# A two-block transformer step on one core: TensorE's expert passes in a row in place of a loop

### What is the reference?

```python
def expert_block(args):
    e, x_b = args
    gu = x_b @ w_gu[e] + b_gu[e]                       # 1024 -> 2048
    gate = jnp.minimum(gu[..., ::2], SWIGLU_LIMIT)
    up = jnp.clip(gu[..., 1::2], -SWIGLU_LIMIT, SWIGLU_LIMIT)
    return ((up + 1.0) * (gate * jax.nn.sigmoid(SWIGLU_ALPHA * gate))) @ w_dn[e] + b_dn[e]
...
yb = lax.map(expert_block, (block_exp, xb)).reshape(n_slots, D)
y = jnp.zeros((T + 1, D), yb.dtype).at[slot_tok].add(yb * slot_g[:, None])[:T]
```

### Which lines change?

On PE the loop over three laps becomes a loop in Python, so that the thirty passes are written out one after another, and every number that PE waits for is a constant. The branch of the two helpers that made these numbers from `lap` goes. SP, ACT and DVE keep their loops, and the arithmetic, the order of PE's matmuls and the buffers stay as they are.

```diff
         def block_at(E, i, j):
-            if isinstance(E, int):
-                return (E + i) * EXPERT_BLOCKS + j
-            return (FIRST + i) * EXPERT_BLOCKS + j
-
-        def loaded_by(E, i, j, lap, extra):
+            return (E + i) * EXPERT_BLOCKS + j
+
+        def loaded_by(E, i, j, extra):
             g = EXPERTS * EXPERT_BLOCKS + j if extra else block_at(E, i, j)
...
-            if isinstance(E, int):
-                return s, done
-            return s, lap * (each * (GROUP * EXPERT_BLOCKS // SLOT_COUNT)) + done
+            return s, done
...
-                with pe.Fori(0, WIDES) as K:
+                for K in range(WIDES):
                     for i in range(GROUP):
-                        expert(K * GROUP + FIRST, i, i == WIDE, i == WIDE + 1, i == WIDE - 1, lap=K)
+                        expert(K * GROUP + FIRST, i, i == WIDE, i == WIDE + 1, i == WIDE - 1)
```

More of the change, by code:

```diff
@@ L1277, in turns_placed, with expert @@
                     mm(ps[0:96, 4, 5 * TURNS:6 * TURNS], C("pick"), TO[:, :], start=True, stop=True).then_inc(pe_step, 1)
-                def expert(E, i, wide=False, after=False, ahead=False, extra=False, lap=0):
+                def expert(E, i, wide=False, after=False, ahead=False, extra=False):
                     first = isinstance(E, int) and E + i == 0
@@ L1294, in products @@
                             for k, half in pairs:
-                                slot, loads = loaded_by(E, i, block + 2 * kq + half, lap, extra)
+                                slot, loads = loaded_by(E, i, block + 2 * kq + half, extra)
                                 if k == 0:
```

### Where does the old version spend its time?

How to read it: one execution, slowest core, us unless ns; L and a number is a source line. 1 busy time by engine, 2 the same in 40 slices (tenths; PEclk the granted TensorE clock), 3 DMA queues, 4 the chain that set the end, 5 groups by cost and what they waited for, 6 DMA issues and landing times.

```text
span 2719.5 us, 41048 instructions
## 1 busy us (share of the span) xinstructions
PE 2630.4 (97%) x17415; PEld 1698.9 (62%) x17415; DVE 739.9 (27%) x1653; ACT 442.0 (16%) x852; POOL 11.5 (0%) x24
## 2 busy tenths in 40 slices
PE   9999999999999999999999998799998999989997
PEld 7777877777778877787778887433433334333432
DVE  1002610010006400035467665322222221212123
ACT  0001310010004200024332224111111110111111
POOL 0000000000000000000000000000000000000000
PEclk9999999999999999999999999799999999999999
DMA  8545154454445344462300104699999999999994
GB/s 290 180 154 199 66 203 153 153 195 148 153 154 200 130 151 153 154 242 99 117 25 4 49 4 172 253 420 420 420 419 415 420 420 414 392 415 420 420 391 187
DMA packets 91908, 637.41 MB, mean 234 GB/s; under 512 B 10664, under 2 KB 10664, under 8 KB 18304
## 3 DMA queue, kind: packets, MB, share of 16 engines
q1 hardware_dynamic: 90000, 628.62, 58.9%
q0 software_dynamic: 1744, 6.43, 1.0%
HBM read 632.38 MB, written 2.62 MB: 233 GB/s over the span
## 4 chain that ended last, share of the span: by engine, by line
PE 57%; issue 40%; DVE 2%; ACT 1%; DMA 0%; DVEq 0%; POOLq 0%; POOL 0%; SPq 0%
PE ps L657 22%; PE ps L668 11%; PE ps L864 6%; PE ps L755 4%; PE ps L815 2%; PE ps L1113 1%; PE ps L1124 1%; PE ps L1129 1%; PE ps L727 1%; PE ps L635 1%; PE ps L900 1%; PE ps L911 1%; PE ps L1025 0%; PE ps L1061 0%; PE ps L737 0%
## 5 line engine op out<-in xcount | busy, mean ns | idle before, releaser
L657 PE MATMUL ps<-X,ring 128*128 128x256 f32 x2816 | 617.9, 380 | 7.2 <-DMA ring<-weights 6.6
L657 PEld LDWEIGHTS ps<-X,ring 128*128 128x128 f32 x2816 | 536.1, 191 | 96.4 <-issue 25.3
L1300 PE MATMUL ps<-arena 128*64 128x512 f32 (+1 forms) x1224 | 352.0, 602 | 10.0 <-issue 10.0
L1300 PE MATMUL ps<-ring,arena 128*64 128x512 f32 (+1 forms) x1248 | 335.3, 596 | 1.3 <-ACT arena L1756 1.3
L668 PE MATMUL ps<-ring,arena 128*128 128x512 f32 x704 | 308.6, 592 | 0.0
L1838 DVE TENSOR_TENSOR arena<-ps,arena 128x512 f32<-128x512 f32 x44 | 30.4, 692 | 820.4 <-PE ps L657 813.0
L1300 PEld LDWEIGHTS ps<-arena 128*64 128x64 f32 (+1 forms) x1224 | 123.6, 145 | 178.5 <-issue 173.8
L668 PEld LDWEIGHTS ps<-ring,arena 128*128 128x128 f32 x704 | 133.8, 190 | 151.3 <-issue 149.2
L1300 PEld LDWEIGHTS ps<-ring,arena 128*64 128x64 f32 (+1 forms) x1248 | 110.0, 140 | 178.8 <-issue 175.2
L864 PE MATMUL ps<-arena,ring 128*128 128x256 f32 x784 | 173.0, 380 | 0.0
L864 PEld LDWEIGHTS ps<-arena,ring 128*128 128x128 f32 x784 | 147.7, 190 | 25.0 <-issue 5.6
(11 more groups left out here) (477 smaller groups left out, 2472.7 us busy)
## 6 DMA issues: line engine op xcount, KB each, us to landing
ring<-weights SPq DMA_DIRECT2D x366, 1024.0 KB, 6.9
arena<-weights SPq DMA_DIRECT2D x153, 1024.0 KB, 16.6
con<-weights SPq DMA_DIRECT2D x25, 1024.0 KB, 16.2
vec<-weights SPq DMA_DIRECT2D x25, 1024.0 KB, 15.6
vec<-weights SPq DMA_DIRECT2D x25, 512.0 KB, 13.8
con<-weights SPq DMA_DIRECT2D x25, 512.0 KB, 15.6
con<-consts SPq DMA_DIRECT2D x1, 1872.5 KB, 13.8
vec<-vectors SPq DMA_DIRECT2D x1, 1671.5 KB, 16.8
```

Of the source, the lines that this page charges most:

```text
L657: last = mm(dst[:, f, :], w[:, k, f * P:(f + 1) * P], X[:, k, :], start=(k == 0), stop=(k == KD - 1))
L1300: last = mm(put(half), stationary(4 * kq + k), part[:, at:at + 512], start=False, stop=(kq == 1 and k == 3))
```

### How fast was the old version?

| what | value |
|---|---|
| time, median of 3 runs | 2717.43 us (2715.28 to 2719.22) |
| the profiled execution's own time | 2721.32 us |
| its span in the trace | 2719.5 us |
| PE busy | 2630.4 us (97%) |
| DVE busy, ACT busy | 739.9 us (27%), 442.0 us (16%) |
| mean granted clock | 0.989 |
| read from HBM | 632.38 MB, 233 GB/s over the span |
| PE, product matmuls of the experts (L1300), four groups | 352.0 + 335.3 + 137.4 + 113.6 us busy |

### What was expected?

PE was taken to set the end, with the DMA almost matched; removing idle time and half-clock matmuls at both edges, 6.86 + 7.16 + 2.24 + 2.59 = 18.9 us, gave 2717.4 less 18.9 = 2698.5 us, range 2694 to 2709 us.

### Did it help?

The kernel needs nearly the same time, 0.18% less.

| | before | after |
|---|---|---|
| time, median of 20 runs each | 2719.22 us (2715.28 to 2724.39) | 2714.70 us (2709.42 to 2720.00) |
| ratio after / before | | 0.9982, 95% interval 0.9976 to 0.9988 |
| span of the profiled execution | 2719.5 us | 2713.0 us |
| PE busy | 2630.4 us | 2631.6 us |

The change makes the kernel faster by 0.18%, 4.5 us (3.3 to 6.5 us by the interval), and not by the 18.9 us that were predicted. The two profiled executions differ by a little more, 6.5 us, as the one before lay 2.1 us above its median. All of this lies inside the expert stage: pass 2 starts at 1791.71 us before and at 1791.81 us after, and from the start of the last pass to the end of the span it is 45.0 us in both (2719.5 - 2674.49 and 2713.0 - 2668.02).

A forecast was written before the change was run, and what follows sets the result against it.

The forecast's parts named there:

- the idle time at the loop's two back edges: PE in the expert stage: stands idle 6.86 and 7.16 us at the two jumps, which the change removes.
- the matmuls at half clock behind it: Seventeen PE matmuls after each jump run at clock 0.50, costing 2.24 and 2.59 us more than at full clock.
- the fetching of code after the jump: At both back edges on PE: the idle time was read as fetching the code of the loop's start.
- PE never waits for a weight block: Expert stage before the change: PE busy nearly all the time, almost matched with the DMA, and the later one.
- a few us: End of the expert stage: PE moved up by 19 us nears the last landing and may wait for weights.
- the DMA's 395 GB/s in the stretch 2300 to 2400 us: Weight stream: held back by full slots, against 419 GB/s behind the first edge; an earlier PE frees slots earlier.
- the back edges that DVE and ACT keep: Their loops stay; PE has a first product of about 7 us before needing them, so little should show.
- The rival: PE's straight code stalls more often: both stalls stay, one more of 9.4 us comes, 2727 us; slower by over 0.2%: 0.04.

### Why the prediction missed: right about the edges, wrong about the weights

**The edges cost 10% more than predicted.** A pass is PE's work for one expert, on 12 blocks of weights that the DMA brings into 15 slots; a lap is ten passes, one of them wide (128 tokens in place of 64), and was one turn of the loop. The prediction took the idle time at the loop's two back edges (6.86 and 7.16 us) and the matmuls at half clock behind it (2.24 and 2.59 us), 18.9 us in all, for the stall that goes. By the starts of passes it was 10.05 and 10.71 us, 20.8 us. The granted clock stood at 0.50 (1.2 GHz) from 2095 to 2100 us, after PE had been idle for 6.9 of 7.7 us; with the idle time gone it stays at 1.00. The prediction read the stall as the fetching of code after the jump. The traces fit this: in the 20 us around the first edge three packets came through the queue named "instruction" (q8), one of them during the longer idle time, and none came there after the change; how much of the stall is the fetch itself is not shown. The change also made the numbers that PE waits for into constants, but that is not what paid: away from the edges, with these numbers made from the loop's register, passes 13 to 16 took 26.86 to 26.93 us, and the straight code took 26.86 us for a pass without a wait for weights. That the stall is the jump's agrees with the Trainium skill, "Runtime: NRT & Kernel Launch", section "Instruction fetch mechanics": a taken branch to a page outside the window has to fetch that page before execution can go on, and prefetch is sequential. In the trace the straight code crosses both places without idle time.

**The step that failed: "PE never waits for a weight block", carried over to the kernel after the change.** It was all but true of the kernel before (0.4 us in pass 7), and it was read as if the weights had room for all of the 18.9 us, with "a few us" at risk at the very end. But the stage has two needs per lap of ten passes that lie close together. PE needs 295.8 us (measured with the straight code and an eighth less weight traffic). The weights need 120 blocks x 1.0486 MB / 420 GB/s = 299.6 us, an estimate from the rate that the DMA held in the traces. Before the change PE's lap was 306.1 us with the stalls in it, and PE was the later. Without them it is the weights' turn, and the lap comes to 302.95 us: the 299.6 us of the stream, and about 3 us in which the stream is held up by full slots (407 GB/s in place of 420 over 100 us). Removing 10 us from the slower of two streams can win, lap after lap, only what it lies above the other. Here it was at most 6.5 us (306.1 - 299.6), and 3.1 us were won (306.1 - 302.95).

**Why the stream was not seen as a limit.** The prediction took the DMA's 395 GB/s in the stretch 2300 to 2400 us as room: an earlier PE would free slots earlier. The room is real but lies behind the wide pass, when PE spends 50.5 us on 12 blocks and the 15 slots fill. The need is in the narrow passes ahead of the next wide one: seven of them take PE 26.86 us each and the DMA 29.96 us, so PE gains about 3 us per pass on the stream. In the wide pass the stream gets 20.5 us ahead (50.5 - 29.96). The nine narrow passes of a lap need 269.6 us of the stream and 245.3 us of PE (295.8 - 50.5), so they spend 24.3 us. They spend 3.8 us more than the wide pass gives, and with the 3.1 us of rate lost to full slots this is 6.9 us per lap; 7.0 and 7.3 us of waits were measured. The stall at the loop's edge had been refilling the stream's lead by 10 us in the middle. Without it PE runs out in passes 15 to 17 and 25 to 27, which lasted 89.9 and 90.2 us after the change where they lasted 82.9 us before.

**Main cause of the measured outcome, shown on the chip.** The kernel gains only 4.5 us because the stream of weights, and no longer PE, sets the pace of a lap once the stalls are gone. Of the 20.8 us that the loop's edges cost, 14.3 us came back as waits for weights. With 7 of 8 columns of each block loaded the same change was worth 19.1 us (2719.12 to 2700.07 us), while the looped kernel did not care about the lighter load (2719.12 against 2720.66 us, ratio 0.9998 with an interval of 0.9988 to 1.0007). And 17.2 us of useless matmuls put where the loop's edges had been, with the full load, cost 2.9 us of the stage by the traces, while 16.0 us of them in the wide passes cost 13.0 us. So two thirds of the time at the edges were free before they were removed.

**Other engines' loops.** The prediction expected little from the back edges that DVE and ACT keep. This held: with 7 of 8 columns of each block loaded, the straight code has no pass longer than 26.87 us behind an edge, though DVE, ACT and SP still loop.

**The end of the kernel.** The prediction put "a few us" at risk in a wait for the last blocks. With the change the DMA falls silent between 2670 and 2680 us and PE's matmuls end between 2690 and 2700 us, so PE is still behind the weights there. The loss was in the passes ahead of the wide ones, not at the end. With 2714.70 us the time lies outside the range of 2694 to 2709 us. It is 16.2 us above the predicted 2698.5 us, of which 1.8 us are the base: the prediction counted from 2717.4 us, and the median of twenty runs before is 2719.22 us. The rival, more stalls in straight code and 2727 us, did not come either: both stalls went and no other took their place.

The traces here hold 420 to 421 GB/s over long stretches, with the DMA share at 1.01. The Trainium skill, "DMA: Bandwidth & Descriptors", section "Where 436 GB/s comes from", gives a ceiling of 435.2 GB/s for the 16 ports, and the measured rate lies 3% below it. The same section says that for transfers between HBM and SBUF the HBM side binds at about 358 GB/s; here, with one core active, 420 GB/s were measured, and the measurement decides.

### What carries over to other kernels?

When two streams are near balance, work out the need of each over one period before pricing a stall: over many periods, a stall in the slower one is worth no more than the distance to the other (here 306.1 us against 299.6 us, 6.5 us and not 10). "No waits for DMA" in a profile says that there is slack now, not how much; compare the pace of both per pass (26.86 against 29.96 us) and ask where the buffers fill and where they drain. To learn what takes the gain back, put useless work where the idle time had been and see whether it is free, or lighten the other stream by an eighth.

### What did the runs show of the hardware?

- A back edge of a loop of ten passes on PE cost about 2 us before the first instructions of the body, about 5 us after a few of them (1.98 to 2.07 us and 4.75 to 5.18 us, in the kernel before and in the one with the lighter load), and a stretch at half clock behind it, 10.05 and 10.71 us in all in the kernel before. Packets of the queue "instruction" came 6 us apart there, and once in about 30 us elsewhere. The back edges that DVE and ACT (busy for 27% and 16% of the span) and SP keep cost nothing that a pass shows.
- Waits that the profile attributes to the DMA were 5.0 us where the passes grew by 14.3 us, as the drawn ends of matmuls (0.59 us, with the next one 0.43 us behind) cover short waits. Starts of the same matmul in successive passes are the better measure.
- From run to run the start of pass 2 moved between 1787.8 and 1791.8 us among the profiled kernels, before any code that they differ in had run on PE. This scatter is about as large as the measured gain, so one execution of each kernel could not have shown it.
